# Shifts, scales and gates made with the weights at rest and the two vectors passing

**Profile.** How to read it: one execution, slowest core, us unless ns; L and a number is a source line. 1 busy time by engine, 2 the same in 40 slices (tenths; PEclk the granted TensorE clock), 3 DMA queues, 4 the chain that set the end, 5 groups by cost and what they waited for, 6 DMA issues and landing times.

```text
span 2342.8 us, 25891 instructions
## 1 busy us (share of the span) xinstructions
PE 2081.0 (89%) x9648; PEld 1350.9 (58%) x9648; DVE 1153.4 (49%) x2688; ACT 727.5 (31%) x1612; POOL 56.7 (2%) x98
## 2 busy tenths in 40 slices
PE   5888898999789697898998859968899997999999
PEld 2644655555444364565555424535578885887887
DVE  1284183545446447155655365773744444333333
ACT  2212324544431122234554110113633223222222
POOL 2000000000000000000000200000000000000000
PEclk9999999999899798999999979987899997999999
DMA  8111111010451211111000512112033331333331
GB/s 262 37 33 40 32 37 37 1 37 28 153 216 63 50 47 36 30 52 37 16 22 10 173 37 64 56 33 55 10 90 93 103 95 52 99 99 92 97 99 63
DMA packets 149148, 157.25 MB, mean 67 GB/s; under 512 B 5724, under 2 KB 110336, under 8 KB 149024
## 3 DMA queue, kind: packets, MB, share of 16 engines
q1 hardware_dynamic: 142592, 135.81, 19.1%
q0 software_dynamic: 6432, 19.78, 3.0%
HBM read 151.37 MB, written 4.19 MB: 66 GB/s over the span
## 4 chain that ended last, share of the span: by engine, by line
PE 73%; DVE 17%; ACT 5%; issue 3%; DMA 2%; POOL 1%; DVEq 0%; ACTq 0%; POOLq 0%
PE psum L697 15%; PE psum L1104 9%; PE psum L1105 9%; PE psum L1106 9%; PE psum L709 5%; PE psum L872 5%; PE psum L724 5%; PE psum L1002 4%; PE psum L905 3%; PE psum L886 3%; PE psum L660 2%; DVE stats L1848 2%; ACT arena L1368 1%; PE psum L742 1%; ACT arena L1201 1%
## 5 line engine op out<-in xcount | busy, mean ns | idle before, releaser
L697 PE MATMUL psum<-arena 128*128 128x512 f32 (+2 forms) x1536 | 557.9, 520 | 8.7 <-ACT arena L1201 4.6
L1201 ACT ACTIVATE arena<-psum 128x256 f32<-128x256 f32 (+6 forms) x524 | 205.9, 421 | 764.5 <-PE psum L660 240.6
L697 PEld LDWEIGHTS psum<-arena 128*128 128x128 f32 x1536 | 293.2, 198 | 235.9 <-issue 208.1
L1104 PE MATMUL psum<-part,part 128*128 128x512 f32 x896 | 350.9, 392 | 10.8 <-DVE part L2179 8.8
L1105 PE MATMUL psum<-part,part 128*128 128x512 f32 x896 | 350.2, 391 | 0.0
L1106 PE MATMUL psum<-part,part 128*128 128x512 f32 x896 | 350.0, 391 | 0.0
L2175 DVE TENSOR_TENSOR part<-arena,part 128x1024 fp32r<-128x1024 f32 x112 | 137.3, 1226 | 251.5 <-ACT part L1201 251.5
L1848 DVE TENSOR_REDUCE stats<-psum 128x1 f32<-128x768 f32 (+6 forms) x208 | 138.7, 708 | 159.0 <-PE psum L872 157.6
L1201 ACT ACTIVATE part<-arena 128x1024 fp32r<-128x1024 f32 (+1 forms) x176 | 151.4, 895 | 200.4 <-PE psum L1106 140.9
L1104 PEld LDWEIGHTS psum<-part,part 128*128 128x128 f32 x896 | 169.3, 189 | 47.4 <-issue 12.2
L1106 PEld LDWEIGHTS psum<-part,part 128*128 128x128 f32 x896 | 169.2, 189 | 35.6
(11 more groups left out here) (253 smaller groups left out, 1943.4 us busy)
## 6 DMA issues: line engine op xcount, KB each, us to landing
arena<-in_w_in SPq DMA_DIRECT2D x72, 512.0 KB, 4.5
arena<-in_w_mlp SPq DMA_DIRECT2D x64, 512.0 KB, 4.0
arena<-in_w_ada SPq DMA_DIRECT2D x48, 512.0 KB, 5.8
arena<-in_w_gate SPq DMA_DIRECT2D x32, 512.0 KB, 4.1
arena<-in_w_out SPq DMA_DIRECT2D x24, 512.0 KB, 3.7
arena<-in_w_in SPq DMA_DIRECT2D x20, 256.0 KB, 3.0
arena<-in_w_branch SPq DMA_DIRECT2D x8, 512.0 KB, 4.5
arena<-in_x POOLq DMA_DIRECT2D x4, 512.0 KB, 9.0
```

The source lines that it names most:

```text
L697: mm = pe.matmul(bank(b)[:, c0:c1], lhs[:, k, m * P:(m + 1) * P], ring.view(tag, l, k // 2)[:, k % 2, c0:c1], start=k == 0, stop=k == kt - 1)
L1104: pe.matmul(dst, lo, x_hi_, start=first, stop=False)
L1201: return act.activation(dst, src, ACT.Copy)
```

**Old kernel.**

| what | value |
|---|---|
| median of 3 runs | 2344.48 us (2341.45 to 2346.87) |
| the profiled execution | 2344.62 us, span 2342.8 us |
| TensorE matmul busy | 2081.0 us, 89% |
| TensorE weight load busy | 1350.9 us, 58% |
| VectorE, ScalarE busy | 1153.4 us (49%), 727.5 us (31%) |
| TensorE on the chain that ended last | 73% |
| loads of `w_ada` | 48 of 512.0 KB, 5.8 us to landing |

**Computes.**

```python
shift, scale, gate = jnp.split(jax.nn.silu(c) @ w_ada + b_ada, 3, axis=-1)
shift_c, scale_c, gate_c = jnp.split(jax.nn.silu(c_ctx) @ w_ada + b_ada, 3, axis=-1)
h = x * (1.0 + scale[:, None]) + shift[:, None]
hc = cx * (1.0 + scale_c) + shift_c
...
x_new = layer_norm(alpha * x + gate[:, None] * (y @ w_out), ln_g, ln_b)
```

**Patch.** The products are made the other way round: a 128x128 block of `w_ada` is the weight, and the two vectors, two columns, pass. For each of the four 128-feature groups of a part there are eight products, summed in PSUM, and the result stands by features at once. The copy by ScalarE, the transposes and the sum over four partial results go; VectorE adds the bias straight from PSUM. The group is the outer loop, so a block of weights is counted as read in the fourth group. A part still yields twice, now after the second and the fourth group.

```diff
-                    for k in range(KT):
-                        if k % 2 == 0:
-                            pe.wait_ge(*ring.landed("ada", l, n, k // 2))
-                        g = 32 * (k % 4)
-                        mm = pe.matmul(bank(0)[g:g + 32, :], csil[:, 2 * k:2 * k + 32], ring.view("ada", l, n, k // 2)[:, k % 2, :], start=k < 4, stop=k >= 4)
-                        if k % 2:
-                            mm.then_inc(mm_done(("weights", ring.number("ada", l, n, k // 2))), 1)
-                    bank_free(0, [ada_act.at("row", l, n)])
-                    yield True
-                    b = 6 + n % 2
-                    open_bank(b)
-                    pe.wait_ge(*ada_act.at("row", l, n))
-                    transposes(raw[n % 2], 4, b).then_inc(turn_done(("ada", l, n)), 1)
-                    bank_free(b, [ada_dve.at("column", l, n)])
-                    yield True
+                    for j in range(4):
+                        for k in range(KT):
+                            if j == 0 and k % 2 == 0:
+                                pe.wait_ge(*ring.landed("ada", l, n, k // 2))
+                            mm = pe.matmul(bank(0)[:, 2 * j:2 * j + 2], ring.view("ada", l, n, k // 2)[:, k % 2, j * P:(j + 1) * P], csil[:, 2 * k:2 * k + 2],
+                                           start=k == 0, stop=k == KT - 1)
+                            if j == 3 and k % 2:
+                                mm.then_inc(mm_done(("weights", ring.number("ada", l, n, k // 2))), 1)
+                        if j % 2:
+                            yield True
+                    bank_free(0, [ada_dve.at("column", l, n)])
...
-            def ada(parts_):
-                for p, (l, n) in enumerate(parts_):
-                    if (l, n) == (0, 4):
-                        act.wait_ge(*rows_pool.at("q", "d", 0, TT - 1))
-                    act.wait_ge(*mm_done.at("weights", ring.number("ada", l, n, KT // 2 - 1)))
-                    if p >= 2:
-                        act.wait_ge(*turn_done.at("ada", *parts_[p - 2]))
-                    copy(raw[n % 2], bank(0)).then_inc(ada_act(("row", l, n)), 1)
-                    yield True
-                    yield True
...
                 for l, n in parts_:
                     yield True
-                    dve.wait_ge(*turn_done.at("ada", l, n))
+                    dve.wait_ge(*mm_done.at("weights", ring.number("ada", l, n, KT // 2 - 1)))
                     bias = cols_a[:, 24 + 24 * l + 4 * n:24 + 24 * l + 4 * n + 4]
-                    sums = ada_t[:, l, 4 * n:4 * n + 4, :]
-                    dve.reduce_sum(sums, bank(6 + n % 2).rearrange("p (j g v) -> p j v g", j=4, g=4)[:, :, 0:2, :], AX).then_inc(ada_dve(("column", l, n)), 1)
-                    dve.wait_ge(*ada_dve.now())
-                    dve.tensor_tensor(sums, sums, bc(bias, 2, [P, 4, 2]), ALU.add).then_inc(ada_dve(("sum", l, n)), 1)
+                    dve.tensor_tensor(ada_t[:, l, 4 * n:4 * n + 4, :], bank(0)[:, 0:8].rearrange("p (j v) -> p j v", v=2),
+                                      bc(bias, 2, [P, 4, 2]), ALU.add).then_inc(ada_dve(("column", l, n)), 1)
```

More of the change, by code:

```diff
@@ L403, in build @@
         setup_act, setup_dve = steps("setup_by_act"), steps("setup_by_dve")
-        ada_act, ada_dve = steps("ada_rows_by_act"), steps("ada_columns_by_dve")
+        ada_dve = steps("ada_columns_by_dve")
         h_act, h_dve = steps("modulated_by_act"), steps("modulated_by_dve")
@@ L1347, in gate_and_ada @@
                         yield True
-                if l < DEPTH - 1:
-                    yield from ada(later_ada(l))
             def prepare(l, k, banks):
@@ L1620, in scalar_program @@
             act.activation(sm[:, 1:3, :], sm[:, 1:3, :], ACT.Exp).then_inc(setup_act(("exp",)), 1)
-            run(ada([(0, n) for n in range(4)]))
             act.wait_ge(*ada_dve.at("scale", 0))
```

**Forecast.** The prediction took TensorE's weight loads, not the passing columns, to set each part's pace: 40 us more beside the attention plus 11 at the opening make 51, or 2395 us, range 2366 to 2445.

**Outcome.** New time over old: 1.0458, so slower.

The changed kernel takes 2451.8 us (median of 4 runs, 2445.27 to 2455.13) against 2344.7 us before: ratio 1.0458, 95% interval 1.0438 to 1.0477, 107 us slower. The profiled execution took 2450.7 us, its span is 2448.7 us. The forecast was 2395 us, at most 2445.

The account below looks back on a forecast made before the run.

Parts of the forecast that it names:

- That it would be slower, and where: Whole kernel: slower with chance 0.94; 40 us lost in the first layer's attention and 11 at the opening.
- a load was priced at the full clock: Each part on TensorE: 64 full loads at 0.11 us each, 7.0 us a part, the load setting the pace.
- the other price: Loads at the clock of 0.50: 0.22 us each, 14 us a part; the loss can be 100 us if the clock falls.
- The size at the full clock: Whole kernel with loads at 0.11 us: 40 us beside the attention plus 11 at the opening, 51 us, or 2395 us.
- the opening cost: First four parts: later parts wait for late blocks, so they end at 50 us instead of 39, 11 us more.
- the later stretch: Eight parts in the first layer's attention: 37 us of added TensorE work, less 5 idle, plus 8 for late blocks: 40 us.
- The late release of the ring's slots: Slots free only in a part's last quarter: 8 us beside the attention, some 3.5 us wait per later opening part.
- Products less transposes: Beside the attention: each part loses 1.92 us of products and about 0.4 of transposes, gains 7.0; eight times 4.7 is 37 us.
- Idle time: Beside the attention: TensorE idle some 9 us in the stretch, of which 5 may take up some of the added work.
- The copy by ScalarE and the sums by VectorE that went: At the opening the dropped copy and turn save nothing; in the faster case dropped copies and turns help reach 2342 us.
- The strongest way to the other side: Two-column loads at half spacing, 0.054 us, 3.5 us a part, taken up by idle time: 2342 us; faster given 0.03.

**Why the prediction was right in direction and wrong in size.**

**The main cause.** The change is 107 us slower (2344.7 to 2451.8) because it turns each part of 512 columns into 64 full 128x128 weight loads with two columns passing, and TensorE runs most of them at its lower clock: the loads come 0.213 us apart at the opening and 0.183 on average beside the attention, instead of 0.112. With the same loads in the same order and 128 columns passing instead of 2, the kernel took 2394.5 us, at a granted clock of 1.00 around a part where the change had 0.50. (At the opening of the change the clock is read from the spacing alone, since the profile's column says 1.00 there.) With each block of weights released early as well, so that TensorE waits for none, the kernel took 2453.5 us with two columns and 2375.7 us with 128: 78 us are the price of the lower clock, and the 31 us that remain over the kernel before go with the 64 loads a part at the full clock. Over all twelve parts the products' busy time grew from 34.1 to 148.9 us, 115 us. Beside the attention the lower clock also slowed the attention's own steps on TensorE, from 35.3 to 50.9 us, while TensorE's idle time there fell from 16.0 to 6.9 us.

**That it would be slower, and where: right.** The forecast had a part bound by its weight loads, not by its two columns, and this cost on TensorE in both places. With the opening alone put back to the old form, the modulation started at 38.9 us again and the kernel took 2423.5 us: about 28 us lie at the opening and 78 beside the attention.

**The step that failed: a load was priced at the full clock.** The forecast took 0.11 us a load, 7.0 us a part. A part at the opening took 13.7 us, and the eight beside the attention 93.8 us together, 11.7 each. The forecast knew the other price (0.22 us a load, 14 us a part, at the granted clock of 0.50) and said that the loss could then be 100 us, but this case stood at the very end of its range (2445) and not in its sum. The kernel before shows 32 such loads, with 62 columns passing, at either price. Its rows here are the weight loads of the first such run, the granted clock around it, and the TensorE work just ahead of the second:

```profile
1600.73 3.65 PEld L1081 LDWEIGHTS psum<-arena 128*128 128x128 f32 x32 [2.18 <-issue]
...
1600.00:1604.00 4.00, 3.24 (x29) 1.00 0.46 135
...
1609.22 0.28 PE L1094 MATMUL psum<-ident,arena 31*128 31x31 f32 x1 [3.92 <-DVE arena L2068]
```

The first run took 3.65 us at 1.00. The second took 6.90 us at 0.50: TensorE had stood idle for 3.92 us shortly before, and the clock did not come back while the 32 loads ran. So that trace did not settle the price. The forecast did not ask whether a stream of loads with two columns can raise the clock, or hold it. In the change it did neither: the first run beside the attention stayed at 0.50 for all of its 13.65 us, and a later run of 32 products, which began at 1.00, ended at 0.51, without a gap in TensorE's work.

The Trainium skill ("TensorE: Matmul & The Clock Gate", Part 1, What's actually happening) says that the clock is set by how busy the engine has been of late. This trace does not bear that out for the busy time that a profile shows: TensorE counts as busy 41.00 of 41 us in a stretch at 0.50, and 7.48 of 8 us at 1.00 with 128 columns passing.

**The size at the full clock: right, the total in part by luck.** With 128 columns passing, a part beside the attention took 7.31 us for the 7.0 of the forecast, and the kernel 2394.5 us for its 2395. But the opening cost 18 us instead of 11 and the later stretch 37 instead of 40, and some 5 us came back elsewhere. The same page of the Trainium skill (Part 2, LDWEIGHTS) gives a load, in nanoseconds, as its columns divided by 1.2; an estimate from it is 107 ns for 128 columns. The 0.112 us of that run agree, the 0.213 us of the change do not.

**The late release of the ring's slots: right as a mechanism, but absent in the change.** The forecast expected that slots which come free only in the last quarter of a part make the next part's blocks late; it added 8 us for this beside the attention and a wait of about 3.5 us for each later part at the opening. In the change TensorE waited for no block of `w_ada`, and releasing the blocks early changed nothing with two columns (2453.5 us). With 128 columns passing the waits appear, 12.0 us in all, and the early release takes the kernel from 2394.5 to 2375.7 us: 9.2 us at the opening and 11.6 beside the attention.

**Other terms.** With 128 columns passing and the blocks released early, the later stretch is 99.7 us against 74.3, 25 us longer. TensorE's busy time in it grew by 31 us (58.4 to 89.5): the products by 41 us (18.9 to 59.8), while the four transposes a part, 5 us in all, went away, and the attention's own steps took 3 us less, at a clock of 1.00 where the kernel before had 0.93. Products less transposes are 36 us for the 37 of the forecast. Idle time took up 6 us (16.0 to 10.2), about the 5 allowed. The copy by ScalarE and the sums by VectorE that went show no gain of their own in these runs.

**The strongest way to the other side: not seen.** It was that loads with two columns passing come at half the spacing, 0.054 us. In none of the runs did loads of 128 columns do so. With half of the products left out, a run of 16 with two columns took 1.84 us at a granted clock of 1.00, 0.115 us each: at the full clock a load took 0.11 us with two columns passing as with 128.

**What to carry to other kernels.**

In this kernel the product of two vectors with a large matrix was faster with the vectors at rest: putting the matrix at rest pays a full load for every 128x128 block, and at the full clock a load (0.11 us) costs what 128 passing columns cost (in the kernel before, 16 matmul instructions passing 512 columns each took 7.09 us, 0.44 us each). Price such a stream at TensorE's lower clock unless a trace shows otherwise, and read the clock from the spacing of the loads, not from the busy share. A lower clock also slows what stands between the loads: here the attention's own steps, by 15.6 us. When a run is slowed by one limit, look for the wait that the next fix will uncover: here the late release of the ring's slots cost nothing until the clock rose, and then some 18 us.

**What the runs showed that was not expected.**

Passing 128 columns instead of 2 made the kernel 57 us faster though 64 times as many columns passed: the load spacing fell from 0.213 to 0.112 us. The granted-clock column read 1.00 in the opening stretch while the loads there came 0.213 us apart, as they did at 0.50 later; with 128 columns the first part took 9.19 us and a later one had 52 loads in 5.88, so the slow start is in the spacing and not in that column. The kernel before shows the same: its first part took 3.64 us under a column of 1.00, where most later ones took 1.92.
